# Key compression beside the recurrence's output norm, its products over four column groups

## What was changed

- The position tables and `cw2` are loaded, and the position columns made, right after the solve (`positions_scalar`); the padded blocks of keys and of values are built on VectorE inside the output norm (`blocks_vector`), into two buffers instead of one; GpSimd clears the buffers (`blocks_pool`).
- TensorE no longer waits for `rwkv_ready` before the compression. Product number `lpos` writes 32 partitions beginning at `32 * (lpos % 4)`, so there are four partial sums. ScalarE copies them out, a product with `sel32` adds them up and transposes them, and the Gelu comes after that.
- The flipped bias is no longer made by products. Once at the start a skewed copy of the bias lines is written to DRAM; each layer reads its bias from it with two DMAs after `rwkv_ready`. Duplicated keys and transposed values come after the compression.
- Five projection steps (`KEY_NORM_STEPS`) stand in the norm of the keys, five (`DECAY_STEPS`) beside the decays, two of those ahead of the exponentials on ScalarE; 20 instead of 25 are left in the solve.

```diff
-def group_norm_vector(dve, cnt, sem, k, x, sq, chunks, n, width, eps, clamp=None):
+def group_squares_vector(dve, cnt, sem, k, x, sq):
...
+def group_norm_vector(dve, cnt, sem, k, x, sq, chunks, n, width, eps, clamp=None):
...
 LORA_STEPS = (14, 17)
-DECAY_STEPS = (17, 22)
-SOLVE_STEPS = (22, 47)
+KEY_NORM_STEPS = (17, 22)
+DECAY_STEPS = (22, 27)
+DECAY_BEFORE_EXP = 2
+SOLVE_STEPS = (27, 47)
 ATTENTION_STEPS = (47, 55)
...
-    project2_scalar(act, cnt, sem, k, DECAY_STEPS)
+    project2_scalar(act, cnt, sem, k, KEY_NORM_STEPS)
+    project2_scalar(act, cnt, sem, k, (DECAY_STEPS[0], DECAY_STEPS[0] + DECAY_BEFORE_EXP))
...
+    project2_scalar(act, cnt, sem, k, (DECAY_STEPS[0] + DECAY_BEFORE_EXP, DECAY_STEPS[1]))
...
     group_norm_tensor(pe, cnt, sem, k, k.ra, 4, SEQ, k.c2["block"])
+    project2_tensor(pe, cnt, sem, k, KEY_NORM_STEPS)
     pe.wait_ge(sem.bonus_ready, cnt.next("bonus_ready"))
...
+    pe.wait_ge(sem.act_bank_free, BANKS + cnt["act_bank"])
+    pe.wait_ge(sem.pe_loaded, 64 * (l + 1))
+    for kind in range(2):
+        pe.wait_ge(sem.act_bank_free, cnt["act_bank"] + 1)
+        bank = k.bank["act"][cnt["act_bank"] % BANKS]
+        pe.transpose(bank[:, 0:32], k.perow[0:32, kind, :], k.ident[0:32, 0:32]).then_inc(sem.act_bank_filled, 1)
+        cnt.next("act_bank")
...
+    group_squares_vector(dve, cnt, sem, k, k.lw, k.ra)
+    blocks_vector(dve, cnt, sem, k)
...
-    pe.wait_ge(sem.act_bank_free, BANKS + cnt["act_bank"])
-    pe.wait_ge(sem.rwkv_ready, cnt.next("rwkv_ready"))
-    for kind in range(2):
-        pe.wait_ge(sem.bias_loaded, 16 * (2 * l + kind + 1))
-        for j in range(4):
-            pe.wait_ge(sem.act_bank_free, cnt["act_bank"] + 1)
-            bank = k.bank["act"][cnt["act_bank"] % BANKS]
-            pe.matmul(bank, k.c2["flip"], k.flipped[:, kind, j * 512:(j + 1) * 512],
-                                       start=True, stop=True).then_inc(sem.act_bank_filled, 1)
-            cnt.next("act_bank")
-    dup = k.c2["dup"].rearrange("p (v n) -> p v n", v=4)
...
-    pe.wait_ge(sem.pe_loaded, 64 * (l + 1))
-    for kind in range(2):
-        pe.wait_ge(sem.act_bank_free, cnt["act_bank"] + 1)
-        bank = k.bank["act"][cnt["act_bank"] % BANKS]
-        pe.transpose(bank[:, 0:32], k.perow[0:32, kind, :], k.ident[0:32, 0:32]).then_inc(sem.act_bank_filled, 1)
-        cnt.next("act_bank")
...
-                half, at = lpos // 16, lpos % 16
+                half, at, g = lpos // 16, lpos % 16, 32 * (lpos % 4)
...
-                ins = pe.matmul(bank[0:31, 0:256], k.zzflat[:, first:first + 30 * 16 + 1:16], panel[:, pos, :],
-                                  start=(lpos == 0), stop=(lpos == 31))
+                ins = pe.matmul(bank[g:g + 32, 0:256], k.zzflat[kind][:, first:first + 31 * 16 + 1:16],
+                                  panel[:, pos, :], start=(lpos < 4), stop=(lpos >= 28), skip_group_check=True)
...
-            ins = pe.transpose(bank[:, hc * 32:hc * 32 + 31], k.hidrow[0:31, hc * P:(hc + 1) * P],
-                                 k.ident[0:31, 0:31])
+            ins = pe.matmul(bank[:, hc * 32:hc * 32 + 32], k.hidrow[:, hc * P:(hc + 1) * P], k.c2["sel32"],
+                              start=True, stop=True)
...
+    for srcs in ((VS, VW), (SV,)):
+        pe.wait_ge(sem.act_bank_free, cnt["act_bank"] + 1)
+        bank = k.bank["act"][cnt["act_bank"] % BANKS]
+        n = 0
+        for src in srcs:
+            for t in range(2):
+                ins = pe.transpose(bank[:, n * P:(n + 1) * P], k.p2[:, src, t * P:(t + 1) * P], k.ident)
+                n += 1
+        ins.then_inc(sem.act_bank_filled, 1)
+        cnt.next("act_bank")
+    pe.wait_ge(sem.act_bank_free, cnt["act_bank"] + 1)
+    bank = k.bank["act"][cnt["act_bank"] % BANKS]
+    for t in range(2):
+        ins = pe.transpose(bank[:, t * IN_G:(t + 1) * IN_G], k.p2[0:IN_G, NG, t * P:(t + 1) * P],
+                             k.ident[0:IN_G, 0:IN_G])
+    ins.then_inc(sem.act_bank_filled, 1)
+    cnt.next("act_bank")
+    dup = k.c2["dup"].rearrange("p (v n) -> p v n", v=4)
+    for src in (KS, KW, SK):
+        for g in range(2):
+            pe.wait_ge(sem.act_bank_free, cnt["act_bank"] + 1)
+            bank = k.bank["act"][cnt["act_bank"] % BANKS]
+            for hh in range(2):
+                ins = pe.matmul(bank[:, hh * SEQ:(hh + 1) * SEQ], dup[:, g * 2 + hh, :], k.p2[:, src, :],
+                                  start=True, stop=True)
+            ins.then_inc(sem.act_bank_filled, 1)
+            cnt.next("act_bank")
...
-def nsa_prepare_scalar(act, cnt, sem, k, l):
-    for kind in range(2):
-        for j in range(4):
-            act.wait_ge(sem.act_bank_filled, cnt.next("act_bank"))
-            bank = k.bank["act"][(cnt["act_bank"] - 1) % BANKS]
-            act.activation(k.bias[:, kind, 2 * j:2 * j + 2, :], bank.rearrange("p (h n) -> p h n", h=2), ACT.Copy).then_inc(sem.act_bank_free, 1)
-    for kind in range(3):
-        for g in range(2):
-            act.wait_ge(sem.act_bank_filled, cnt.next("act_bank"))
-            bank = k.bank["act"][(cnt["act_bank"] - 1) % BANKS]
-            act.activation(k.kp[:, kind, 2 * g:2 * g + 2, :], bank.rearrange("p (h n) -> p h n", h=2), ACT.Copy).then_inc(sem.act_bank_free, 1)
-    for a, n in ((0, 2), (2, 1)):
-        act.wait_ge(sem.act_bank_filled, cnt.next("act_bank"))
-        bank = k.bank["act"][(cnt["act_bank"] - 1) % BANKS]
-        act.activation(k.vtt[:, a:a + n, :, :], bank[:, 0:n * 256].rearrange("p (s t n) -> p s t n", s=n, t=2), ACT.Copy).then_inc(sem.act_bank_free, 1)
-    act.wait_ge(sem.act_bank_filled, cnt.next("act_bank"))
-    bank = k.bank["act"][(cnt["act_bank"] - 1) % BANKS]
-    act.activation(k.gt, bank[:, 0:48].rearrange("p (t n) -> p t n", t=2), ACT.Copy).then_inc(sem.act_bank_free, 1)
+    pe.wait_ge(sem.rwkv_ready, cnt.next("rwkv_ready"))
+def positions_scalar(act, cnt, sem, k, l):
+    act.wait_ge(sem.y_ready, cnt.next("y_ready"))
+    for kind, (pos, w2) in enumerate(((k.a["nsa_pe_k_2"][l], k.a["nsa_ck_w2_2"][l]),
+                                      (k.a["nsa_pe_v_2"][l], k.a["nsa_cv_w2_2"][l]))):
+        for half in range(2):
+            act.dma_start(k.perow[0:32, kind, half * 64:half * 64 + 64], pos).then_inc(sem.pe_loaded, 16)
+        act.dma_start(k.cw2[:, kind, :, :], w2.rearrange("(c p) n -> p c n", p=P)).then_inc(sem.w2_loaded, 16)
...
+def nsa_prepare_scalar(act, cnt, sem, k, l):
...
-        act.activation(k.hidrow[0:31, :], bank[0:31, 0:256], ACT.Gelu).then_inc(sem.act_bank_free, 1)
-        if kind == 0:
-            act.wait_ge(sem.act_bank_free, BANKS + cnt["act_bank"])
-            act.nop().then_inc(sem.hidden_read, 1)
-            cnt.next("hidden_read given")
+        act.activation(k.hidrow, bank[:, 0:256], ACT.Copy).then_inc(sem.act_bank_free, 1)
...
-        act.activation(k.hid[:, :, 0:31],
-                                            bank[:, 0:64].rearrange("p (c n) -> p c n", c=2)[:, :, 0:31], ACT.Copy).then_inc(sem.act_bank_free, 1)
+        act.activation(k.hid, bank[:, 0:64].rearrange("p (c n) -> p c n", c=2), ACT.Gelu).then_inc(sem.act_bank_free, 1)
...
+    for a, n in ((0, 2), (2, 1)):
+        act.wait_ge(sem.act_bank_filled, cnt.next("act_bank"))
+        bank = k.bank["act"][(cnt["act_bank"] - 1) % BANKS]
+        act.activation(k.vtt[:, a:a + n, :, :], bank[:, 0:n * 256].rearrange("p (s t n) -> p s t n", s=n, t=2), ACT.Copy).then_inc(sem.act_bank_free, 1)
+    act.wait_ge(sem.act_bank_filled, cnt.next("act_bank"))
+    bank = k.bank["act"][(cnt["act_bank"] - 1) % BANKS]
+    act.activation(k.gt, bank[:, 0:48].rearrange("p (t n) -> p t n", t=2), ACT.Copy).then_inc(sem.act_bank_free, 1)
+    act.wait_ge(sem.rwkv_ready, cnt.next("rwkv_ready"))
+    act.wait_ge(sem.skew_stored, 16)
+    for kind in range(2):
+        src = bass.AP(k.skew_dram, kind * 8 * P * 385 + P - 1, [[384, P], [P * 385, 8], [1, 256]])
+        act.dma_start(k.bias[:, kind, :, :], src).then_inc(sem.bias_loaded, 16)
+    for kind in range(3):
+        for g in range(2):
+            act.wait_ge(sem.act_bank_filled, cnt.next("act_bank"))
+            bank = k.bank["act"][(cnt["act_bank"] - 1) % BANKS]
+            act.activation(k.kp[:, kind, 2 * g:2 * g + 2, :], bank.rearrange("p (h n) -> p h n", h=2), ACT.Copy).then_inc(sem.act_bank_free, 1)
...
-def nsa_prepare_vector(dve, cnt, sem, k, l):
-    dve.memset(k.zz, 0.0)
-    dve.memset(k.kcp, 0.0)
-    dve.memset(k.vcp, 0.0)
-    dve.memset(k.ew, 0.0)
-    dve.tensor_scalar(k.cmadd, k.c2["cmp_mask"], -1.0, -NEG, ALU.add, ALU.mult).then_inc(sem.blocks_zeroed, 1)
-    dve.wait_ge(sem.blocks_zeroed, cnt.next("blocks_zeroed given"))
+def blocks_vector(dve, cnt, sem, k):
+    dve.wait_ge(sem.blocks_zeroed, cnt.next("blocks_zeroed"))
...
-        if kind == 1:
-            dve.wait_ge(sem.hidden_read, cnt.next("hidden_read"))
...
-                ins = dve.tensor_tensor(k.zz[rows, half, g, :].rearrange("p (n l) -> p n l", l=16), z, pe, ALU.add)
```

(67 more changed lines are left out.)

## The program it belongs to

```python
def rwkv7_mixer(zr, zk, zv, zw, za, zg, w0, w2, a0, a2, g2, k_k, k_a, r_k, ln_w, ln_b):
    ...
    _, y = lax.scan(step, s0, (tm(r_h), tm(w_h), tm(k_h), tm(v_h), tm(kk), tm(a_h)))
    y = tm(y)
    mu = jnp.mean(y, axis=-1, keepdims=True)
    var = jnp.mean(jnp.square(y - mu), axis=-1, keepdims=True)
    y = ((y - mu) * lax.rsqrt(var + RWKV_GN_EPS)).reshape(B, S, C) * ln_w + ln_b
    bonus = jnp.sum(r_h * k_h * r_k, axis=-1, keepdims=True) * v_h
    return ((y + bonus.reshape(B, S, C)) * g).astype(zr.dtype)

def nsa_compress(z, pe, w1, w2):
    B, S, G, dh = z.shape
    n_sub = NSA_CMP_LEN // NSA_CMP_STRIDE
    chunks = z.reshape(B, S // NSA_CMP_STRIDE, NSA_CMP_STRIDE, G, dh)
    n_cmp = S // NSA_CMP_STRIDE - n_sub + 1
    blocks = jnp.concatenate([chunks[:, j:j + n_cmp] for j in range(n_sub)], axis=2)
    blocks = blocks + pe[None, None, :, None, :]
    flat = blocks.transpose(0, 3, 1, 2, 4).reshape(B, G, n_cmp, NSA_CMP_LEN * dh)
    return jax.nn.gelu(flat @ w1, approximate=False) @ w2

def second_block(x, ...):
    for l in range(DEPTH):
        u = rmsnorm(x, ln1_w[l])
        proj = u @ w_in[l]
        ...
        o_a = rwkv7_mixer(...)
        o_b = nsa_mixer(...)       # k_cmp, v_cmp = nsa_compress(kc), nsa_compress(vc); biased attention
        o_c = swa_sink_mixer(...)  # biased attention
        merged = g_a * (o_a @ w_br_a[l]) + g_b * (o_b @ w_br_b[l]) + g_c * (o_c @ w_br_c[l])
        x = x + merged @ w_out[l]
        x = x + peer_ffn(rmsnorm(x, ln2_w[l]), ...)
    return rmsnorm(x, lnf_w)
```

## Baseline

| | |
|---|---|
| median of 3 runs | 4461.64 us (4461.47 to 4474.2) |
| profiled execution, its own time | 4464.88 us |
| its span | 4463.1 us |
| PE busy | 3064.6 us (69%), 12892 instructions |
| DVE busy | 2349.3 us (53%) |
| ACT busy | 663.1 us (15%) |
| POOL busy | 1234.8 us (28%) |

### One profiled run, no edit

How to read it: one execution, slowest core, us unless ns; L and a number is a source line. 1 busy time by engine, 2 the same in 40 slices (tenths; PEclk the granted TensorE clock), 3 DMA queues, 4 the chain that set the end, 5 groups by cost and what they waited for, 6 DMA issues and landing times. The chain is left out here.

```text
span 4463.1 us, 35335 instructions
## 1 busy us (share of the span) xinstructions
PE 3064.6 (69%) x12892; PEld 2029.1 (45%) x12892; DVE 2349.3 (53%) x4552; ACT 663.1 (15%) x1541; POOL 1234.8 (28%) x1081
## 2 busy tenths in 40 slices
PE   7988899999879987988960450267897891152045
PEld 3456344444568876866750110016785781010012
DVE  1047223201363224444389898763443549998866
ACT  2062111101401002004210000001101610000010
POOL 0002000000010000000057777770000017777775
PEclk9988899999979997989985775688999996586578
DMA  5246122222114441123388999993224158999997
GB/s 183 69 159 208 47 76 76 90 80 76 50 47 135 139 131 39 58 68 95 114 315 298 360 363 350 389 383 115 67 58 105 48 193 306 320 369 333 372 365 302
DMA packets 422899, 819.81 MB, mean 184 GB/s; under 512 B 25487, under 2 KB 288837, under 8 KB 422470
## 3 DMA queue, kind: packets, MB, share of 16 engines
q0 software_dynamic: 147744, 538.77, 32.7%
q1 hardware_dynamic: 268238, 271.76, 19.6%
q10 hardware_dynamic: 6744, 7.01, 0.5%
HBM read 816.38 MB, written 1.07 MB: 183 GB/s over the span
## 5 line engine op out<-in xcount | busy, mean ns | idle before, releaser
L2423 POOL DMA_INDIRECT main<-in_peer_u,ints x308 | 375.5, 1219 | 1727.5 <-DVE ints L2307 1623.5
L2190 PE MATMUL bank<-main,scratch 128*128 128x512 f32 x404 | 256.3, 768 | 525.9 <-DMA main<-in_peer_v,ints 340.4
L2190 PE MATMUL bank<-scratch 128*128 128x512 f32 x268 | 172.0, 776 | 502.0 <-DMA scratch<-in_peer_v,ints 500.2
L1168 PE MATMUL bank<-main,ring 128*128 128x512 f32 (+1 forms) x1408 | 459.0, 490 | 11.1 <-ACT main L481 11.1
L1319 PE MATMUL bank<-xreg,ring 128*128 128x256 f32 (+1 forms) x1760 | 401.1, 386 | 6.8 <-DVE xreg L1289 6.8
L2190 PEld LDWEIGHTS bank<-main,scratch 128*128 128x128 f32 x404 | 83.7, 230 | 700.4 <-issue 644.4
L2377 DVE CUSTOM_DVE_ANT_0 main<-main 128x1024 f32<-128x1024 f32 x308 | 370.0, 1224 | 32.1 <-DMA main<-in_peer_u,ints 26.2
L2423 POOL DMA_INDIRECT main<-in_peer_v,ints x308 | 337.7, 1096 | 94.9 <-issue 90.9
L1168 PEld LDWEIGHTS bank<-main,ring 128*128 128x128 f32 x1408 | 270.7, 192 | 199.3 <-issue 180.2
L1319 PEld LDWEIGHTS bank<-xreg,ring 128*128 128x128 f32 (+1 forms) x1760 | 333.3, 193 | 57.0 <-issue 10.8
L2190 PEld LDWEIGHTS bank<-scratch 128*128 128x128 f32 x268 | 55.5, 229 | 615.3 <-issue 595.8
(11 more groups left out here) (394 smaller groups left out, 4469.8 us busy)
## 6 DMA issues: line engine op xcount, KB each, us to landing
ring<-in_w_in SPq DMA_DIRECT2D x78, 1024.0 KB, 5.1
ring<-in_w_ada SPq DMA_DIRECT2D x48, 1024.0 KB, 5.3
ring<-in_w_up SPq DMA_DIRECT2D x44, 1024.0 KB, 5.0
ring<-in_w_out SPq DMA_DIRECT2D x16, 1024.0 KB, 5.4
ring<-in_w_down SPq DMA_DIRECT2D x16, 1024.0 KB, 5.1
ring<-in_peer_wq SPq DMA_DIRECT2D x16, 1024.0 KB, 5.4
ring<-in_nsa_ck_w SPq DMA_DIRECT2D x16, 512.0 KB, 6.3
ring<-in_nsa_cv_w SPq DMA_DIRECT2D x16, 512.0 KB, 7.8
```

The costliest lines, as they stand in the source:

```text
L1168: ins = pe.matmul(bank[:, t0:TOK], panel[:, kc, m * P:(m + 1) * P], k.xn[:, kc, t0:TOK], start=(kc == 0), stop=(kc == DC - 1))
L2190: ins = pe.matmul(banks[half], k.diag[:, d % DIAGS, :], k.gather[n % slots][:, half * 512:half * 512 + 512], start=(j == mine[0]), stop=(j ...
L2423: pool.indirect_dma_start(k.gather[n % slots], None, rows, bass.IndirectOffsetOnAxis(ap=k.expert[:, t, j:j + 1], axis=0)).then_inc(sem.row ...
```

## Expected

It took TensorE to bound the solve and the output norm's VectorE chain to hold up the first softmax. 2 x (13 + 32) = 90 us, less 3 us for the skewed bias, gave 4375 us, range 4348 to 4414.

## Timing with the edit

New time over old: 0.975, so faster.

| | before | after |
|---|---|---|
| median | 4461.56 us (4458.03 to 4474.2) | 4354.08 us (4332.32 to 4367.68) |
| ratio | | 0.975, 95% interval 0.9702 to 0.9797 |
| span of the profiled execution | 4463.1 us | 4330.5 us |

The account below looks back on a forecast made before the run.

Parts of the forecast that it names:

- TensorE bounds the solve, and five steps fewer are worth 13 us per layer: Solve: TensorE busy 144.45 of 149.00 us; five projection steps leaving it save at most 17 us, taken as 13.
- the 3.3 us that the forecast gave one step: Solve: one projection step holds TensorE about 3.3 us and shows as 3.62.
- The steps are free in the norm of the keys: Norm of the keys, a stretch not read: VectorE steps run there without TensorE, so the moved steps cost nothing.
- Nothing else changes in the inputs: Inputs stage: the forecast's sum has no gain or cost there; the moved steps count as free.
- The compression stage gains 32 us per layer: After the solve: compression moves up and the flip goes, so the first softmax starts near 2022 instead of 2054.
- full overlap: Compression products in four column groups overlap fully: that part is worth 37 us, time about 4365.
- no overlap: Compression products do not overlap at all: that part is worth 14 us, time about 4411.
- its slowest case: Moved steps add 17 us per layer, products don't overlap, clearing and bias DMAs eat the rest: about 4478 us; slower 0.03.
- The norm grows by 6 us, hidden: Output norm after the solve: slower by about 6 us, but this stays hidden.
- 3 us for the skewed bias: Writing the skewed bias once costs 3 us, taken off the total gain.

## Looking back

### Why the prediction was right on the time, and which of its steps failed

The main cause of the outcome (4461.56 to 4354.08 us, ratio 0.975, interval 0.9702 to 0.9797) is that the key and value compression no longer stands behind the recurrence's output norm. From the end of the solve to the first softmax each layer took 75.9 us and now takes 46.9, in sum 58 us. With nothing but the wait for the norm put back, that stage took 65.1 us: 18.2 of the 29.0 us per layer are the earlier start. In layer 0 the key products began 6.9 us after the end of the solve instead of 38.4 and took 3.69 us instead of 15.44. Against that the tail from the last value product to the first softmax grew from 2.9 to 13.5 us, as transposed values, duplicated keys and the bias load moved into it. How the other 10.8 us share out among the flip that is gone, the earlier loads and clearing, the faster key products and the longer tail was not measured one by one, but for the column groups (5.3 us). Two smaller causes stand beside it: five projection steps fewer in the solve (15.2 us per layer when they were put back, 13.4 of them at equal clock), and ScalarE's exponentials ahead of three evictions (10.9 us per layer when that order was undone).

The prediction named 4375 us with a range of 4348 to 4414, and the time fell inside, 21 us below the centre. Its steps one by one:

- **TensorE bounds the solve, and five steps fewer are worth 13 us per layer: right.** The two traces alone gave 23.2 and 9.1 us, because a solve at a mean granted clock of 0.88 was compared with one at 0.93, and one at 0.97 with one at 0.94. Over all profiled executions the solves with 25 steps average 220.3 us (4 solves) and those with 20 steps 206.4 us (12 solves): 13.9 us. At the same mean granted clock of 0.97 one with 25 steps took 212.2 us and one with 20 steps 199.2: 13.0. At 0.93 the one with five steps put back took 219.6 and the changed kernel's 206.2: 13.4. No row shows the 3.3 us that the forecast gave one step; ScalarE evicted the steps of the inputs stage 3.45 us apart.
- **The steps are free in the norm of the keys: right.** With the steps in the inputs stage it took 65.8 and 66.8 us, without them 69.0 and 67.3. They even help a little: without them TensorE idles 16.53 us, and the eight records behind the gap take 3.78 us at a granted clock of 0.50; with them 1.89 us at 1.00.
- **Nothing else changes in the inputs: wrong, and the largest miss.** That stage fell from 81.0 and 78.4 to 65.8 and 66.8 us, 27 us in both layers that the sum had at zero. The diff says that only two of the five decay steps stay ahead of the exponentials on ScalarE, and the prediction passed over that line. Before, ScalarE evicted five steps, one in 3.45 us as TensorE made them, and only then served the exponentials that VectorE waited for. With five evictions ahead of them again and all else as changed, the stage took 77.2 us. These 10.9 us and the 1.8 us that the stage lost without the steps in the norm of the keys make 12.7 of the 13.4 us per layer.
- **The compression stage gains 32 us per layer: nearly right in size (29.0), wrong in its terms.** The prediction had each kind's products at 8 us after 15.44, as a guess between full and no overlap, the blocks ready 10 us into the norm, and 12 us from the last product to the first softmax. Measured: blocks ready after 6.9 us, 3.69 us for the key products, about a quarter of the 14.03 us in one group, 17.9 us for the value products, 10 us of which are waits for their own panels, and a tail of 13.5 us. By the prediction full overlap would have given 37 us, and no overlap only 14; its own terms give 40 (two kinds at a quarter of 15.44 us) and 17 (two kinds at 15.44 us), and the 4478 us of its slowest case is not worked out. With all products in one column group the stage still gained 23.7 us (52.2 after 75.9), so the four groups are worth about 5.3 us per layer and not 23.
- **What the sum lacked was the DMA as the next limit.** Faster key products ask for the value panels earlier and closer together, but 4 MB per layer at the 219 GB/s of that stretch need about 19 us (an estimate), and from the issue of the first load to the last panel's first product it was 24.0 us. With alternating groups the value products ended 33.5 us after the solve, with neighbouring products in the same group 34.6 us. With half of each value panel loaded the stage fell from 46.9 to 39.0 us, which shows that the loads held it. The waits also cost clock: the value products and the gaps between them passed at a granted clock of 0.50 and the tail behind them at 0.75, while with the slower products of neighbouring groups, which waited for no load in that layer, the tail ran at 1.00 and took 12.0 us instead of 13.5.
- **The norm grows by 6 us, hidden: right in kind.** From the end of the last state update to the end of the norm it took 23.4 us instead of 20.4, 3 us more and not 6, and the compression ended 9.4 us after it.
- **3 us for the skewed bias: not shown.** The start of the second block moved 2.8 us later in the changed kernel, but lay between 1666.4 and 1672.7 us in the other executions with that store.

So the centre came close in the compression stage by luck: two misses nearly cancelled there, fuller overlap than assumed and the waits for the panels. It lay 21 us high in all chiefly because the inputs stage was left out. The three stages sum to 117 us in the profiled pair (58, 32 and 27); the medians differ by 107.

On the products, the Trainium skill, page "TensorE: Matmul & The Clock Gate", Part 3, states that small matmuls on different tiles of the array run concurrently, and under "Measured speedup vs the span model" it gives 2.38 times for three column tiles of M=32. The traces agree that they overlap and show 3.8 times with four groups (14.03 us in one group, 3.69 us in four, both for 64 records in float32 at a granted clock of 1.00). In the stage little of it arrived: TensorE's products of both kinds took 29.7 us in one group (14.03 + 15.71) and 11.5 in four (3.69 + 4 x 1.95), 18 us less, and the first softmax came 5.3 us earlier.

### What to carry to other kernels

Before a product loop is sped up, add up the bytes that it consumes from the moment that the ring lets them be requested, and compare that time with the new loop: here products 3.8 times faster brought about 5 us of 29, while starting the same loop earlier, in TensorE's idle time beside the norm, brought 18.2. In a diff that moves filler work between engines' streams, read every engine's order: an eviction queue ahead of a function that another engine waits for was worth 11 us per layer here, and it was one number in the diff. Look too at what is queued behind the loop: the duplicated keys and the bias load use nothing of the value products, and yet stand behind them in the engines' order, in the 13.5 us tail. Compare stages between landmarks over several executions, as the granted clock alone moved one and the same 20-step solve between 199.2 and 210.6 us.

### What the runs showed of the hardware

- Float32 products of 32 columns with alternating column groups: 3.69 us for 64 records of 128x256, 0.058 us each; all in one group 14.03 us at a granted clock of 1.00 and 15.71 us at 0.89, 0.22 and 0.25 us each. With groups changed only every 8 products it took 11.61 us at 1.00 and 13.69 us at 0.88, less than in one group. Why blocks of one group are already faster was not tried.
- The value panels are loaded as two halves of 64 partitions each, both from the same 512 KB of the source. While they ran, the DMA moved 191 to 243 GB/s, and 343 to 350 GB/s at the end of that stretch (1949 to 1976 us), when the loads of the next panels, over all 128 partitions, were in flight. Whether the halves are the reason was not tried.
- After an idle time of 16.53 us TensorE ran eight records in 3.78 us at a granted clock of 0.50, and in 1.89 us at 1.00 where it had been busy up to them: the two levels of its clock, 1.2 and 2.4 GHz. The value products, with waits of 3.1 to 3.8 us for their panels between them, ran 16 records in 1.95 us at a granted clock of 0.50; the 64 key records took 3.69 us at 1.00.
- The same 20 steps and the same solve take 199.2, 206.2 or 210.5 us at mean granted clocks of 0.97, 0.93 and 0.90. The windows view of both solves of the kernel with neighbouring products in one group, whose solve is that of the changed kernel:

```profile
1738.10:1937.30 199.20, 187.32 (x1303) 172.98 (x1302) 88.60 (x137) 7.66 (x20) 0.00 (x0) 0.97 0.20 54
3083.90:3294.40 210.50, 199.35 (x1303) 184.17 (x1301) 88.87 (x138) 7.66 (x20) 0.00 (x0) 0.90 0.19 51
```

  The records are the same in number, and only the clock column sets the two lines apart. A difference of 10 us between two profiled solves is therefore no finding by itself.
